# Summing the squares for RMSNorm group by group inside the residual projections of a hybrid decoder layer

## The chip, the cores and the metric

One Trainium2 chip, eight cores; every core runs the same program on its own prompt row (2048 tokens) and 16 of the 128 sample rows (8 tokens each). The time is that of the slowest core, in device microseconds. Matrix products run in bf16 with f32 accumulation; the residual stream and the norms' scales are f32.

## What is computed

One decoder layer, in this order, with the residual x in f32:

```python
def _rms(x, g):
    xf = x.astype(jnp.float32)
    y = xf * lax.rsqrt(jnp.mean(xf * xf, axis=-1, keepdims=True) + EPS)
    return (y * g.astype(jnp.float32)).astype(x.dtype)

x = _swiglu_half(x, g_ffn1, w_ffn1_in, w_ffn1_out)
z = _rms(x, g_mix) @ w_mix_in
...
x = x + jnp.concatenate([p, cb * yc], axis=-1) @ w_mix_out
x = _cross_attn(x, g_xq, w_xq, w_xo, mem_k, mem_v)
x = _swiglu_half(x, g_ffn2, w_ffn2_in, w_ffn2_out)
y = _rms(x, g_final)
```

`_swiglu_half` adds half of a SwiGLU feed-forward (width 2816) of the normed x; the mix is four trailing-window means and four short convolutions; the attention has 4 heads over 256 memory tokens. So each of the four residual projections (FFN1 out, mix out, attention out, FFN2 out) is followed by an RMSNorm over the 1024 channels, the last of them the output norm.

## The kernel before

**Layout.** The residual `xT` is kept transposed: 128 partitions by 8 channel blocks by tokens. A core's tokens are worked in two passes. Pass 0 has prompt tokens 0 to 1023 and, in FFN1, the mix and the query projection, the 128 sample tokens; pass 1 has prompt tokens 1024 to 2047, and takes the sample tokens along in the attention's output projection, FFN2 and the output. A pass is cut into chunks (`subs`): chunk 0 and chunk 1 of 512 tokens, and, where the sample tokens are there, chunk S of 128. So FFN1 out and mix out have three chunks in pass 0 and two in pass 1, attention out and FFN2 out two in pass 0 and three in pass 1.

**A residual projection** (`proj_accum`). For each chunk and each of the 8 output blocks `o`, TensorE sums `kk` matmuls (8 in mix and attention, 6 in the last third of an FFN) in one PSUM bank, through `mm_group` (line 210), and DVE adds the bank to `xT` (line 347 with the factor 1/2 of the FFNs, line 351 without). FFN projections are done in three thirds, and only the last third passes `after`.

**The norm** (`norm_sub`, `norm_apply`). ACT squares all 8 blocks of a chunk in one instruction into `sq` (line 311); TensorE sums over the channels with 8 matmuls against a matrix of ones over 1024 (line 210, tile `ps<-sq,ones_n`); ACT takes Ln and Exp of the sum (lines 319 and 321); DVE scales the 8 blocks into the next stage's input `hT` or, for the output norm, into `scr` (line 327). `proj_accum` calls it through `after`, one chunk late: the norm of chunk 0 is written into the program behind the matmuls of chunk 1, and that of the last chunk right behind the one before it. `next_norm(gi)` is the callback between stages. `final_sub` is the one at the end of pass 1: norm, 32 transposes for a chunk of 512 (line 214), copies by ACT and DVE into `io` (lines 665 and 667), and an output DMA. In pass 0 the callback `aft` of FFN2 norms the outputs, transposes the staged tokens of pass 1 into `xT` (copies at lines 474 and 477) and norms those for FFN1; four output chunks follow as hooks in FFN1.

**Order.** Each engine runs its instructions in the order in which the Python code adds them. `Prog.add` notes for each operation which resources it reads and writes, and `emit` puts a semaphore wait ahead of an instruction wherever another engine's result or release is needed. `xT` is tracked by chunk and block (`XR(si, k)`), `sq` as one resource, the eight PSUM banks one by one, given out in turn by `nb()`. `mnT` and the memory's norm use `sq` once at the start, and the pool branch of the mix keeps its `DT` tiles in the same memory (lines 773 to 782). POOL issues the weight loads (line 257) into four slots, a load waiting for the slot's last reader; SP issues the token loads and the outputs. During FFN2 of pass 0 hooks run the sample tokens' attention between the pieces, with the K and V cache loads (`ck`, `cv`) on POOL's queue; two of the hooks run behind the two chunks of the last third (`sub_hook`).

**Lines named below:** 386 and 388 are the Silu and the product in an FFN piece; 731 is the history copy of the pool branch; 913 copies the queries out of PSUM; 932 is the Exp of the prompt's attention.

Of the kernel before, what the change touches and what calls it, by code (L numbers as in the profile page):

```python
# [9 lines left out]
ALU = mybir.AluOpType  # L10
# [106 lines left out]
def build_program(dbg_stage=None, skip=()):  # L117
# [78 lines left out]
    bank_ctr = [0]  # L196
    sg_ctr = [0]

    def nb():
        b = bank_ctr[0] % 8  # L200
        bank_ctr[0] += 1
        return b

    def BK(b):
        return ("ps", b)
# [99 lines left out]

    rs_ctr = [0]

    def norm_sub(src, sub, gi, dst):
        (si, c0, n) = sub
        xr = [XR(si, k) for k in range(8)]  # L310
        P.add("act", (lambda e: e.activation(out=sq[:, :, 0:n], in_=src[:, :, c0:c0 + n], func=AF.Square)),  # L311
              reads=xr, writes=["sq"])
        b = nb()
        mm_group(ps[b][:, 0:n], [(ones_n[:], sq[:, k, 0:n]) for k in range(8)], ["sq", "c_ones_n"], b)
# [21 lines left out]

    def proj_accum(blocks, subs, rhs_of, rhs_res_of, half_scale, kk=8, after=None, sub_hook=None):
        pending = []
        for (si, c0, n) in subs:
            for o in range(8):  # L340
                blk = blocks[o // 4]
                sv = slot_view_blk(blk, kk, 512)
                b = nb()
                mm_group(ps[b][:, 0:n], [(sv[:, k, (o % 4) * 128:(o % 4 + 1) * 128], rhs_of(si, c0, n, k)) for k in range(kk)],
                         wres(blk, 1) + rhs_res_of(si), b)
                if half_scale:
                    P.add("dve", (lambda e, b=b, o=o, c0=c0, n=n: e.scalar_tensor_tensor(  # L347
                        out=xT[:, o, c0:c0 + n], in0=ps[b][:, 0:n], scalar=0.5, in1=xT[:, o, c0:c0 + n], op0=ALU.mult, op1=ALU.add)),
                        reads=[BK(b), XR(si, o)], writes=[XR(si, o)])
                else:  # L350
                    P.add("dve", (lambda e, b=b, o=o, c0=c0, n=n: e.tensor_tensor(  # L351
                        out=xT[:, o, c0:c0 + n], in0=ps[b][:, 0:n], in1=xT[:, o, c0:c0 + n], op=ALU.add)),
                        reads=[BK(b), XR(si, o)], writes=[XR(si, o)])
            if sub_hook is not None:
                sub_hook()
            if after is not None:
                if pending:
                    after(pending.pop())
                pending.append((si, c0, n))
        if after is not None and pending:  # L360
            after(pending.pop())
# [144 lines left out]
    if "kv" not in skip:  # L506
        memT = scr[:, 0:2048].rearrange("p (k t) -> p k t", k=8)
        for mc in range(2):
            load_tokens(mem[mc * 128:(mc + 1) * 128, :], mc * 128, 0, dst3=memT, res_of=(lambda k: "R0"))
        if early_x:  # L510
            for tcn in range(8):
                load_tokens(x_p[tcn * 128:(tcn + 1) * 128, :], tcn * 128, tcn // 4)
            load_tokens(x_s[:, :], 1024, 2)
        mnT = scr_bf[:, 5632:5632 + 2048].rearrange("p (k t) -> p k t", k=8)
        if "kv_norm" not in skip:
            P.add("act", (lambda e: e.activation(out=sq[:, :, 0:256], in_=memT[:, :, :], func=AF.Square)), reads=["R0"], writes=["sq"])
            b = nb()
            mm_group(ps[b][:, 0:256], [(ones_n[:], sq[:, k, 0:256]) for k in range(8)], ["sq", "c_ones_n"], b)
            r = rstd[0]
            P.add("act", (lambda e, b=b, r=r: e.activation(out=r[:, 0:256], in_=ps[b][:, 0:256], func=AF.Ln, bias=EPS, scale=1.0)),  # L520
                  reads=[BK(b)], writes=[("rstd", 0)])
            P.add("act", (lambda e, r=r: e.activation(out=r[:, 0:256], in_=r[:, 0:256], func=AF.Exp, scale=-0.5)), reads=[("rstd", 0)], writes=[("rstd", 0)])
            for k in range(8):
                P.add("dve", (lambda e, k=k, r=r: e.scalar_tensor_tensor(
                    out=mnT[:, k, :], in0=memT[:, k, :], scalar=gains[:, 3, k:k + 1], in1=r[:, 0:256], op0=ALU.mult, op1=ALU.mult)),
                    reads=["R0", ("rstd", 0), "c_gains"], writes=["R2"])
# [148 lines left out]
    def final_sub(sub):  # L675
        final_norm(sub, 0)
        for tcn in range(sub[2] // 128):
            final_out_chunk(sub, tcn, cur_pass[0], 0)

    def next_norm(gi):  # L680
        def f(sub):
            r, rr, xr = norm_sub(xT, sub, gi, hT)
# [5 lines left out]
    for pss in range(2):  # L688
# [17 lines left out]
        if "mix" not in skip:  # L706
# [8 lines left out]
            def mkset(q):  # L715
                base = scr if q == 0 else scr2
                nm = ("R0", "R1", "R2") if q == 0 else ("Q0", "Q1", "Q2")
                A0_, S1_, S2_ = base[:, 0:1408], base[:, 1408:2816], base[:, 2816:4224]
                sv3 = lambda t_: t_[:, 1040:1040 + 368].rearrange("p (s r) -> p s r", s=16)
                return dict(A0=A0_, S1=S1_, S2=S2_, A0s=sv3(A0_), S1s=sv3(S1_), S2s=sv3(S2_), nm=nm,  # L720
                            DT=DTf_all[:, q * 2048:q * 2048 + 1152], dtr=("DT", q),
                            UGs=A0_[:, 1040:1040 + 160].rearrange("p (s r) -> p s r", s=16),
                            Ys=S1_[:, 1024:1152].rearrange("p (s t) -> p s t", s=16))
            sets = [mkset(0), mkset(1)]
# [25 lines left out]
            def poolB(g, S):  # L750
# [6 lines left out]
                for lvl in range(g + 1):  # L757
# [12 lines left out]
                    kstep *= 2  # L770
                sb_, ss_, sr_ = bufs[cur]
                DT, dtr, r0 = S["DT"], S["dtr"], S["nm"][0]
                P.add("dve", (lambda e: e.scalar_tensor_tensor(
                    out=DT[:, 0:1024], in0=sb_[:, 15:1039], scalar=1.0 / w, in1=A0[:, 15:1039], op0=ALU.mult, op1=ALU.subtract)),
                    reads=[sr_, r0], writes=[dtr])
                if pss == 0:
                    P.add("dve", (lambda e: e.tensor_tensor(out=tmp16[:, :], in0=sb_[:, 15:31], in1=invc[:, g, :], op=ALU.mult)),
                          reads=[sr_, "c_invc"], writes=["tmp16"])
                    P.add("dve", (lambda e: e.tensor_tensor(out=DT[:, 0:16], in0=tmp16[:, :], in1=A0[:, 15:31], op=ALU.subtract)),
                          reads=["tmp16", r0], writes=[dtr])  # L780
                if has_s:
# [174 lines left out]
        if "ffn2" not in skip:  # L956
            aft = final_sub if "final" not in skip else None
            if pss == 0 and preload_next:
                def aft(sub):
                    (si_, c0_, n_) = sub  # L960
                    if si_ == 0:
                        stage_loads(1)
                        final_norm(sub, 0)
                    else:
                        final_norm(sub, 1)
                        for sb_ in SUB_P:
                            staged_to_xT(sb_[0])
                            next_norm(0)(sb_)
# [99 lines left out]
```

How the kernel before makes its waits and increments, by code:

```python
    def emit(self, eng, handle, esem, dsem, final_wait=False):  # L89
        waited = {}
        for o in self.ops[eng]:
            for d in o.deps:
                if d.dma_key is not None:
                    sem = dsem[d.dma_key]
                    if d.dma_key in self.wait_all_keys:
                        val = 16 * self.dma_count[d.dma_key]
                    else:
                        val = 16 * d.dma_idx
                else:
                    sem = esem[d.eng]
                    val = d.sig_val
                key = id(sem)
                if waited.get(key, 0) < val:
                    handle.wait_ge(sem, val)
                    waited[key] = val
                    WAIT_COUNT[eng] = WAIT_COUNT.get(eng, 0) + 1
            ins = o.fn(handle)
            if o.dma_key is not None:
                ins.then_inc(dsem[o.dma_key], 16)
            elif o.signal:
                ins.then_inc(esem[eng], 1)
        if final_wait:
            for k, cnt in self.dma_count.items():
                handle.wait_ge(dsem[k], 16 * cnt)
```

## Time and profile before

| what | us |
|---|---|
| three runs: median (lowest to highest) | 1805.35 (1685.03 to 1924.25) |
| the profiled execution | 1682.07 |
| its span on the slowest core, first to last instruction | 1680.5 |
| spans of the eight cores | 1667.7 to 1680.5 |
| TensorE busy (89% of the span) | 1495.0 |
| DVE busy (36%) | 611.9 |
| ACT busy (24%) | 410.4 |
| POOL busy (9%) | 158.0 |

The profile is of one execution, on its slowest core. Matmuls are pipelined and their ends are modelled, so that TensorE's busy share isn't its share of peak. "Idle before" is the time an engine stood still ahead of an instruction, with what ended it; where several waits end together the one named may not be the one that counted. The granted clock is 1.00 at 2.4 GHz and 0.50 at 1.2 GHz; its mean over the span is 0.946 on this core.

### The profile page before, as it was taken

Reading aid. Unit: us, or ns where it says so; the run is one execution under the profiler, and the core shown is the slowest. Engines: PE = TensorE matmul, PEld = TensorE weight load, DVE = VectorE, ACT = ScalarE, POOL = GpSimd, SP = SyncE. Lnnn points to the kernel's source line nnn. Section 1 sums busy time; section 2 is a strip of 40 time slices with the busy share of each in tenths; the row PEclk is TensorE's granted clock in tenths of the full one; section 3 lists DMA queues with packets and bytes.
Section 4 is the critical chain, followed back from the end, with each engine's and each line's share of the span. In section 5 each row is a group of like instructions: output and inputs, shape, how many; then the busy total and the mean of one; then the engine's idle time right before and its main releaser. Section 6 shows DMA issues by size and latency. Waiting matters only on the chain.

```text
span 1680.5 us, 23126 instructions; the slowest of 8 cores (1667.7 to 1680.5 us)
## 1 busy us (share of the span) xinstructions
PE 1495.0 (89%) x8516; PEld 751.5 (45%) x8516; DVE 611.9 (36%) x1046; ACT 410.4 (24%) x631; POOL 158.0 (9%) x191
## 2 busy tenths in 40 slices
PE   4699999976989889999976999997798889999994
PEld 3255555533444345545543444442343345454544
DVE  1412323265642442324254232325553352322235
ACT  1421010133124333231333201013213431011122
POOL 1011100110100012212110010111000000010000
PEclk9699999987999999999987999998999989999997
DMA  9259444442543169896990666543253333373402
GB/s 209 48 76 172 61 69 61 67 43 19 79 79 43 27 88 138 119 156 105 152 199 13 113 102 96 73 63 38 30 91 50 51 51 51 50 101 51 64 1 113
DMA packets 175179, 135.02 MB, mean 80 GB/s; under 512 B 29485, under 2 KB 160685, under 8 KB 175070
## 3 DMA queue, kind: packets, MB, share of 16 engines
q0 software_dynamic: 167344, 111.29, 49.1%
q1 hardware_dynamic: 7726, 22.26, 3.8%
q8 instruction: 71, 1.16, 0.3%
q14 instruction: 38, 0.31, 0.1%
HBM read 233.21 MB, written 11.60 MB: 146 GB/s over the span
## 4 chain that ended last, share of the span: by engine, by line
PE 82%; DVE 6%; ACT 5%; DMA 4%; issue 3%; DVEq 0%; SPq 0%; ACTq 0%; POOLq 0%
PE ps L210 79%; PE ps L214 3%; DVE hT L327 2%; ACT sq L311 1%; DVE scr L762 1%; DMA scr<-ck 1%; ACT ET L932 1%; DVE scr L327 1%; DMA scr<-cv 1%; DVE scr L836 1%; DMA io<-x_p 1%; DMA io<-x_s 1%; DMA io<-st_pool 1%; ACT rstd L937 1%; ACT rstd L319 0%
## 5 line engine op out<-in xcount | busy, mean ns | idle before, releaser
L210 PE MATMUL ps<-hT,wsl 128*128 128x512 bf16 (+1 forms) x4736 | 903.3, 353 | 5.8 <-DVE scr L731 5.1
L210 PEld LDWEIGHTS ps<-hT,wsl 128*128 128x128 bf16 x4736 | 430.8, 99 | 470.4 <-issue 32.0
L210 PE MATMUL ps<-U,wsl 128*128 128x512 bf16 (+1 forms) x2080 | 390.7, 350 | 6.0 <-DVE U L847 6.0
L388 DVE TENSOR_TENSOR U<-ps,sg 128x512 bf16<-128x512 f32 (+1 forms) x220 | 134.2, 611 | 486.5 <-PE ps L210 449.8
L210 PEld LDWEIGHTS ps<-U,wsl 128*128 128x128 bf16 x2080 | 187.3, 98 | 204.1 <-issue 13.0
L386 ACT ACTIVATE sg<-ps 128x512 f32<-128x512 f32 (+1 forms) x220 | 117.1, 533 | 602.4 <-PE ps L210 595.9
L347 DVE SCALAR_TENSOR_TENSOR xT<-ps,xT 128x512 f32<-128x512 f32 (+1 forms) x240 | 145.1, 610 | 171.5 <-PE ps L210 167.6
L210 PE MATMUL ps<-sq,ones_n 128*128 128x512 bf16 (+2 forms) x208 | 62.0, 462 | 77.5 <-ACT sq L311 40.5
L327 DVE SCALAR_TENSOR_TENSOR hT<-xT,gains_sb,rstd 128x512 bf16<-128x512 f32 (+1 forms) x160 | 94.6, 665 | 64.9 <-ACT rstd L321 64.9
L311 ACT ACTIVATE sq<-xT 128x4096 bf16<-128x4096 f32 (+1 forms) x25 | 77.4, 3096 | 103.0 <-DVE xT L351 58.4
L210 PEld LDWEIGHTS ps<-sq,ones_n 128*128 128x128 bf16 x208 | 22.6, 121 | 112.0 <-issue 103.6
L351 DVE TENSOR_TENSOR xT<-ps,xT 128x512 f32<-128x512 f32 (+1 forms) x80 | 47.6, 608 | 68.2 <-PE ps L210 68.2
L257 POOL DMA_DIRECT2D wsl<-w_f1i x44 | 38.6, 882 | 302.4 <-PE ps L210 270.2
L257 POOL DMA_DIRECT2D wsl<-w_f2i x44 | 38.6, 885 | 246.4 <-PE ps L210 246.4
L943 DVE TENSOR_TENSOR hT<-ps,rstd 128x512 bf16<-128x512 f32 x32 | 20.6, 686 | 85.2 <-ACT rstd L938 85.2
L214 PE MATMUL ps<-identf,io 128*128 128x128 f32 (+2 forms) x100 | 20.6, 377 | 27.5 <-DMA io<-st_pool 12.5
L319 ACT ACTIVATE rstd<-ps 128x512 f32<-128x512 f32 (+1 forms) x25 | 13.3, 533 | 111.2 <-PE ps L210 111.2
L214 PE MATMUL ps<-identf,scr 128*128 128x128 f32 x136 | 22.9, 336 | 18.6 <-DVE scr L327 18.6
L257 POOL DMA_DIRECT2D wsl<-w_mi x26 | 22.8, 892 | 154.8 <-PE ps L210 154.8
L214 PEld LDWEIGHTS ps<-identf,scr 128*128 128x128 f32 x136 | 21.3, 179 | 21.5 <-issue 20.2
L214 PEld LDWEIGHTS ps<-identf,io 128*128 128x128 f32 (+2 forms) x100 | 16.7, 200 | 31.0 <-issue 30.7
L816 DVE TENSOR_TENSOR scr<-ps,sg 128x512 f32<-128x512 f32 x16 | 11.1, 692 | 50.6 <-PE ps L210 48.6
(118 smaller groups left out, 634.6 us busy)
## 6 DMA issues: line engine op xcount, KB each, us to landing
wsl<-w_f1i POOLq DMA_DIRECT2D x44, 512.0 KB, 10.3
wsl<-w_f2i POOLq DMA_DIRECT2D x44, 512.0 KB, 10.0
wsl<-w_f1o POOLq DMA_DIRECT2D x8, 1024.0 KB, 10.3
scr<-ck POOLq DMA_DIRECT2D x16, 512.0 KB, 9.3
scr<-cv POOLq DMA_DIRECT2D x16, 512.0 KB, 7.4
wsl<-w_f2o POOLq DMA_DIRECT2D x8, 1024.0 KB, 13.7
y_p<-io SPq DMA_DIRECT2D x16, 512.0 KB, 3.5
wsl<-w_mi POOLq DMA_DIRECT2D x24, 256.0 KB, 5.8
```

The costliest lines, as they stand in the source:

```text
L210: P.add("pe", (lambda e, l=l, r=r, i=i: e.matmul(out_ap, lhsT=l, rhs=r, start=(i == 0), stop=(i == n - 1))), reads=reads, writes=[BK(b)])
L214: P.add("pe", (lambda e: e.transpose(out_ap, in_ap, ident_ap)), reads=reads + ["c_identf", "c_identb"], writes=[BK(b)])
L257: batch.append(P.add("pool", (lambda e, dst=dst, src=src: e.dma_start(out=dst, in_=src.rearrange("(k p) n -> p k n", p=128))), writes=[("w ...
L311: P.add("act", (lambda e: e.activation(out=sq[:, :, 0:n], in_=src[:, :, c0:c0 + n], func=AF.Square)), reads=xr, writes=["sq"])
L327: P.add("dve", (lambda e, k=k: e.scalar_tensor_tensor(out=dst(k, c0, n), in0=src[:, k, c0:c0 + n], scalar=gains[:, gi, k:k + 1], in1=r[:, ...
L347: P.add("dve", (lambda e, b=b, o=o, c0=c0, n=n: e.scalar_tensor_tensor(out=xT[:, o, c0:c0 + n], in0=ps[b][:, 0:n], scalar=0.5, in1=xT[:, o ...
L351: P.add("dve", (lambda e, b=b, o=o, c0=c0, n=n: e.tensor_tensor(out=xT[:, o, c0:c0 + n], in0=ps[b][:, 0:n], in1=xT[:, o, c0:c0 + n], op=AL ...
L386: P.add("act", (lambda e: e.activation(out=s_[:, 0:n], in_=ps[bg][:, 0:n], func=AF.Silu)), reads=[BK(bg)], writes=[("sg", sgi)])
L388: P.add("dve", (lambda e: e.tensor_tensor(out=U[:, jl, c0:c0 + n], in0=ps[bu][:, 0:n], in1=s_[:, 0:n], op=ALU.mult)), reads=[BK(bu), ("sg" ...
L762: P.add("dve", (lambda e, srcb=srcb, dstb=dstb, lo=lo, kstep=kstep: e.tensor_tensor(out=dstb[:, lo:1039], in0=srcb[:, lo:1039], in1=srcb[: ...
L836: P.add("dve", (lambda e, yv=yv, uf=uf, kk_=kk_, d=d: e.scalar_tensor_tensor(out=yv, in0=uf(d), scalar=cw[:, kk_ * 4 + j:kk_ * 4 + j + 1], ...
L943: P.add("dve", (lambda e, bo=bo, c=c, c0=c0, n=n, r=r: e.tensor_tensor(out=hT[:, c, c0:c0 + n], in0=ps[bo][:, 0:n], in1=r[:, 0:n], op=ALU. ...
```

## The change

`proj_accum`, where it has a callback, now squares each output block as soon as DVE has added it (a Square of one block, 512 or 128 columns, on ACT), and issues the ones-matmul of that block on TensorE two groups later, into a bank (`bss`) that is taken for the chunk before its groups and pinned so that `nb()` passes over it. The ones-matmuls still open at the end of a chunk are issued there, ahead of the hook and the callback. The callback gets the bank, and `norm_sub` then begins at Ln and unpins the bank after Exp. Norms elsewhere (at the start, the memory's, and FFN1's of pass 1) stay as they were. `sq` is tracked in eight parts, and `DT` now counts as three of them.

```diff
+    pinned = set()
+
     def nb():
-        b = bank_ctr[0] % 8
-        bank_ctr[0] += 1
-        return b
+        while True:
+            b = bank_ctr[0] % 8
+            bank_ctr[0] += 1
+            if b not in pinned:
+                return b
...
+    SQ_ALL = [("sq", o_) for o_ in range(8)]
+
+    def norm_sub(src, sub, gi, dst, bss=None):
...
+        if bss is None:
+            P.add("act", (lambda e: e.activation(out=sq[:, :, 0:n], in_=src[:, :, c0:c0 + n], func=AF.Square)),
+                  reads=xr, writes=SQ_ALL)
+            b = nb()
+            mm_group(ps[b][:, 0:n], [(ones_n[:], sq[:, k, 0:n]) for k in range(8)], SQ_ALL + ["c_ones_n"], b)
+        else:
+            b = bss
...
+        if bss is not None:
+            pinned.discard(bss)
...
     def proj_accum(blocks, subs, rhs_of, rhs_res_of, half_scale, kk=8, after=None, sub_hook=None):
         pending = []
+        inc = after is not None and INC_NORM
         for (si, c0, n) in subs:
+            bss = None
+            if inc:
+                bss = nb()
+                pinned.add(bss)
+            ssq = []
+
+            def ss_mm(o_, bss=bss, n=n):
+                P.add("pe", (lambda e: e.matmul(ps[bss][:, 0:n], lhsT=ones_n[:], rhs=sq[:, o_, 0:n], start=(o_ == 0), stop=(o_ == 7))),
+                      reads=[("sq", o_), "c_ones_n"], writes=[BK(bss)])
             for o in range(8):
...
+                if inc:
+                    P.add("act", (lambda e, o=o, c0=c0, n=n: e.activation(out=sq[:, o, 0:n], in_=xT[:, o, c0:c0 + n], func=AF.Square)),
+                          reads=[XR(si, o)], writes=[("sq", o)])
+                    ssq.append(o)
+                    if len(ssq) > 2:
+                        ss_mm(ssq.pop(0))
+            while ssq:
+                ss_mm(ssq.pop(0))
             if sub_hook is not None:
                 sub_hook()
             if after is not None:
                 if pending:
-                    after(pending.pop())
-                pending.append((si, c0, n))
+                    after(*pending.pop())
+                pending.append(((si, c0, n), bss))
...
-                            DT=DTf_all[:, q * 2048:q * 2048 + 1152], dtr=("DT", q),
+                            DT=DTf_all[:, q * 2048:q * 2048 + 1152], dtr=("sq", q * 4), dtr_all=[("sq", q * 4 + z_) for z_ in range(3)],
...
-                def aft(sub):
+                def aft(sub, bss=None):
                     (si_, c0_, n_) = sub
                     if si_ == 0:
                         stage_loads(1)
-                        final_norm(sub, 0)
+                        final_norm(sub, 0, bss=bss)
                     else:
-                        final_norm(sub, 1)
+                        final_norm(sub, 1, bss=bss)
```

`next_norm`, `final_norm` and `final_sub` pass `bss` on in the same way.

## Rows read from the trace of the kernel before

**Rows 1.** page: head, and the chain that ended last by engine

```profile
span 1680.5 us, 23126 instructions; the slowest of 8 cores (1667.7 to 1680.5 us)
...
PE 82%; DVE 6%; ACT 5%; DMA 4%; issue 3%; DVEq 0%; SPq 0%; ACTq 0%; POOLq 0%
```

**Rows 2.** page's costliest groups (TensorE); tile view of sq (ACT)

```profile
L210 PE MATMUL ps<-sq,ones_n 128*128 128x512 bf16 (+2 forms) x208 | 62.0, 462 | 77.5 <-ACT sq L311 40.5
...
L311 ACT ACTIVATE sq<-xT x25: 1040/3601/3617, 52.7 to 1669.4; 128x4096 bf16<-128x4096 f32 x20, 128x1024 bf16<-128x1024 f32 x5
```

**Rows 3.** timeline: start, duration, instruction, [idle before]; mix to attention, pass 1

```profile
1268.77 1.89 PE L210 MATMUL ps<-sq,ones_n 128*128 128x512 bf16 x8
...
1270.75 0.60 ACT L319 ACTIVATE rstd<-ps 128x512 f32<-128x512 f32 x1 [11.13 <-PE ps L210]
...
1272.17 5.39 DVE L327 SCALAR_TENSOR_TENSOR hT<-xT,gains_sb,rstd 128x512 bf16<-128x512 f32 x8 [2.44 <-ACT rstd L321]
1275.83 3.57 PE L210 MATMUL ps<-sq,ones_n 128*128 128x512 bf16 x8 [5.17 <-DVE hT L327]
1279.19 13.14 PE L210 MATMUL ps<-hT,wsl 128*128 128x512 bf16 x55
...
1282.29 0.60 ACT L913 ACTIVATE U<-ps 128x512 bf16<-128x512 f32 x1 [1.47 <-PE ps L210]
```

**Rows 4.** timeline: FFN1 to mix, pass 1

```profile
1146.37 1.89 PE L210 MATMUL ps<-sq,ones_n 128*128 128x512 bf16 x8
1146.71 0.69 DVE L347 SCALAR_TENSOR_TENSOR xT<-ps,xT 128x512 f32<-128x512 f32 x1 [0.60 <-PE ps L210]
...
1151.06 5.39 DVE L327 SCALAR_TENSOR_TENSOR hT<-xT,gains_sb,rstd 128x512 bf16<-128x512 f32 x8 [3.67 <-ACT rstd L321]
...
1165.33 7.03 PE L210 MATMUL ps<-hT,wsl 128*128 128x512 bf16 x24 [5.13 <-DVE scr L731]
```

**Rows 5.** timeline: FFN2 of pass 0 to FFN1 of pass 1

```profile
852.91 0.54 PE L210 MATMUL ps<-ETs,scr 128*128 128x8 bf16 x16 [2.71 <-DMA scr<-cv]
...
869.77 5.39 DVE L327 SCALAR_TENSOR_TENSOR scr<-xT,gains_sb,rstd 128x512 f32<-128x512 f32 x8 [2.39 <-ACT rstd L321]
...
878.37 5.39 DVE L327 SCALAR_TENSOR_TENSOR scr<-xT,gains_sb,rstd 128x512 f32<-128x512 f32 x8 [3.21 <-ACT rstd L321]
```

**Rows 6.** timeline: FFN1 to mix, pass 0 (three chunks)

```profile
359.74 1.67 DVE L347 SCALAR_TENSOR_TENSOR xT<-ps,xT 128x128 f32<-128x128 f32 x8
...
365.08 7.49 DVE L327 SCALAR_TENSOR_TENSOR hT<-xT,gains_sb,rstd 128x512 bf16<-128x512 f32 x16 [3.68 <-ACT rstd L321]
```

**Rows 7.** timeline: mix to attention, pass 0 (three chunks)

```profile
497.00 1.66 DVE L351 TENSOR_TENSOR xT<-ps,xT 128x128 f32<-128x128 f32 x8
...
504.41 1.91 PE L210 MATMUL ps<-hT,wsl 128*128 128x512 bf16 x4
```

**Rows 8.** timeline: the end of pass 1, chunks 1 and S

```profile
1651.79 2.06 DVE L347 SCALAR_TENSOR_TENSOR xT<-ps,xT 128x128 f32<-128x128 f32 x8
...
1658.25 5.39 DVE L327 SCALAR_TENSOR_TENSOR scr<-xT,gains_sb,rstd 128x512 f32<-128x512 f32 x8 [4.40 <-ACT rstd L321]
...
1669.36 1.05 ACT L311 ACTIVATE sq<-xT 128x1024 bf16<-128x1024 f32 x1
...
1671.26 0.28 ACT L319 ACTIVATE rstd<-ps 128x128 f32<-128x128 f32 x1 [0.85 <-PE ps L210]
...
1672.04 2.19 DVE L327 SCALAR_TENSOR_TENSOR scr<-xT,gains_sb,rstd 128x128 f32<-128x128 f32 x8 [1.78 <-ACT rstd L321]
```

**Rows 9.** two idles (timeline) and their stretches (windows: busy by engine, PEclk, DMA)

```profile
548.74 0.59 PE L210 MATMUL ps<-ET,ones 128*128 128x512 bf16 x2 [1.26 <-ACT ET L932]
...
503.00:585.00 82.00, 73.26 (x381) 34.34 (x382) 25.37 (x44) 34.18 (x60) 3.49 (x4) 0.98 0.28 39
...
728.17 1.62 PE L214 MATMUL ps<-identb,scr 128*128 128x128 bf16 x16 [1.79 <-DMA scr<-ck]
...
728.00:732.00 4.00, 3.83 (x22) 2.36 (x23) 0.85 (x2) 1.20 (x2) 1.58 (x2) 0.57 1.15 165
```

More of the change, by code:

```diff
@@ L19 @@
 SAME_ENG_WAW = False
+INC_NORM = True
 WAIT_COUNT = {}
@@ L306, in build_program @@
     rs_ctr = [0]
-    def norm_sub(src, sub, gi, dst):
+    SQ_ALL = [("sq", o_) for o_ in range(8)]
+    def norm_sub(src, sub, gi, dst, bss=None):
         (si, c0, n) = sub
         xr = [XR(si, k) for k in range(8)]
[L311 to L314, printed above, removed]
+        if bss is None:
[5 more added lines that the diff above has]
+            b = bss
         ri = rs_ctr[0] % 2
@@ L357, in proj_accum @@
                 if pending:
-                    after(pending.pop())
-                pending.append((si, c0, n))
+                    after(*pending.pop())
+                pending.append(((si, c0, n), bss))
         if after is not None and pending:
-            after(pending.pop())
+            after(*pending.pop())
     def ffn(tag, gi, subs, hooks=None, prenormed=False, after=None, pre_last=None, blk_hooks=None):
@@ L515, in build_program @@
         if "kv_norm" not in skip:
-            P.add("act", (lambda e: e.activation(out=sq[:, :, 0:256], in_=memT[:, :, :], func=AF.Square)), reads=["R0"], writes=["sq"])
+            P.add("act", (lambda e: e.activation(out=sq[:, :, 0:256], in_=memT[:, :, :], func=AF.Square)), reads=["R0"], writes=SQ_ALL)
             b = nb()
-            mm_group(ps[b][:, 0:256], [(ones_n[:], sq[:, k, 0:256]) for k in range(8)], ["sq", "c_ones_n"], b)
+            mm_group(ps[b][:, 0:256], [(ones_n[:], sq[:, k, 0:256]) for k in range(8)], SQ_ALL + ["c_ones_n"], b)
             r = rstd[0]
@@ L645, in build_program, with final_norm @@
     yT3b = scr2[:, 0:4096].rearrange("p (k t) -> p k t", k=8)
-    def final_norm(sub, which=0):
+    def final_norm(sub, which=0, bss=None):
         ybuf = yT3 if which == 0 else yT3b
         yres = ["R0", "R1", "R2"] if which == 0 else ["Q0", "Q1", "Q2"]
-        r, rr, xr = norm_sub(xT, sub, 5, None)
+        r, rr, xr = norm_sub(xT, sub, 5, None, bss=bss)
         norm_apply(xT, sub, 5, (lambda k, c0_, n_: ybuf[:, k, 0:n_]), r, rr, xr, (lambda si_: yres))
@@ L673, in final_out_chunk, with final_sub @@
         P.add("sp", (lambda e, i=i, dst=dst: e.dma_start(out=dst, in_=io[i][:, :])), reads=[("io", i)], dma_key=f"io{i}")
-    def final_sub(sub):
-        final_norm(sub, 0)
+    def final_sub(sub, bss=None):
+        final_norm(sub, 0, bss=bss)
         for tcn in range(sub[2] // 128):
@@ L680, in next_norm, with f @@
     def next_norm(gi):
-        def f(sub):
-            r, rr, xr = norm_sub(xT, sub, gi, hT)
+        def f(sub, bss=None):
+            r, rr, xr = norm_sub(xT, sub, gi, hT, bss=bss)
             norm_apply(xT, sub, gi, (lambda k, c0, n: hT[:, k, c0:c0 + n]), r, rr, xr, (lambda si: [("hT", si)]))
@@ L772, in poolB @@
                 DT, dtr, r0 = S["DT"], S["dtr"], S["nm"][0]
+                dtw = S["dtr_all"]
                 P.add("dve", (lambda e: e.scalar_tensor_tensor(
                     out=DT[:, 0:1024], in0=sb_[:, 15:1039], scalar=1.0 / w, in1=A0[:, 15:1039], op0=ALU.mult, op1=ALU.subtract)),
-                    reads=[sr_, r0], writes=[dtr])
+                    reads=[sr_, r0], writes=dtw)
                 if pss == 0:
@@ L779, in poolB @@
                     P.add("dve", (lambda e: e.tensor_tensor(out=DT[:, 0:16], in0=tmp16[:, :], in1=A0[:, 15:31], op=ALU.subtract)),
-                          reads=["tmp16", r0], writes=[dtr])
+                          reads=["tmp16", r0], writes=dtw)
                 if has_s:
@@ L783, in poolB @@
                         out=DT[:, 1024:1152].rearrange("p (s t) -> p s t", s=16), in0=ss_[:, :, 15:23], scalar=1.0 / w, in1=A0s[:, :, 15:23],
-                        op0=ALU.mult, op1=ALU.subtract)), reads=[sr_, r0], writes=[dtr])
+                        op0=ALU.mult, op1=ALU.subtract)), reads=[sr_, r0], writes=dtw)
             def poolC(g, S):
@@ L789, in poolC @@
                     b = nb()
-                    mm_group(ps[b][:, 0:n], [(poolw[:, g, :], DT[:, c0:c0 + n])], [dtr, "c_poolw"], b)
+                    mm_group(ps[b][:, 0:n], [(poolw[:, g, :], DT[:, c0:c0 + n])], S["dtr_all"] + ["c_poolw"], b)
                     P.add("act", (lambda e, b=b, c0=c0, n=n: e.activation(out=U[:, g, c0:c0 + n], in_=ps[b][:, 0:n], func=AF.Copy,
@@ L962, in aft @@
                         stage_loads(1)
-                        final_norm(sub, 0)
+                        final_norm(sub, 0, bss=bss)
                     else:
-                        final_norm(sub, 1)
+                        final_norm(sub, 1, bss=bss)
                         for sb_ in SUB_P:
```

## Prediction

> **What bounds the kernel now.** I read the page first, then its chain of waits, then the timeline around each place where the changed code runs. TensorE is the bound: the chain that ends last is TensorE for 82% of a span of 1680.5 us, DVE and ACT hold 6% and 5% [rows 1]. An edit is therefore worth only what it takes out of TensorE's idle time, or puts there. The ones-matmuls that sum the squares are 208 instructions, 62 us busy, and TensorE sat idle 77.5 us before them; the big Square that feeds 20 of the 25 norms takes 3.6 us [rows 2]. That is the time at stake: under 5% of the span, spread over the norms, and the change touches 20 of the 25.
>
> The profiled execution took 1682.07 us, 1.6 us more than its span. The three runs have a median of 1805.35, but the lowest is 1685.03, 0.2% from the profiled one. My sum is made against the profiled execution and my forecast is for an execution like it.
>
> **The pattern today.** The timeline shows a plain hand-over, from mix to attention in pass 1 (two chunks of 512). TensorE ends chunk 1 at 1268.77 and runs the ones-matmuls of chunk 0 (1.89 us); then Ln and Exp of chunk 0, which with their hand-overs take 1272.17 - 1270.75 = 1.42 us; DVE scales chunk 0 in 5.39 us. ACT meanwhile squares chunk 1 whole, TensorE idles 5.17 us for it, sums it at the half clock (8 matmuls in 3.57 us, against 1.89) and starts attention at 1279.19 [rows 3].
>
> **What is added: a flush.** After each of the 8 output groups comes a 512-column Square, and its ones-matmul is issued two groups later. A group takes 6 or 8 matmuls of 0.216 us, 1.3 to 1.73 us. From the end of a group to its ones-matmul: 0.33 us until DVE starts its add, which takes 0.69 (the last matmul gives way to the next at 1146.37, the add starts at 1146.71 [rows 4]), 0.10 to ACT, a Square estimated at 0.62, 0.14 back to TensorE: 1.88 us. (0.60 is what a 512-column ACT copy takes [rows 3]; an eighth of the 3.6 us Square would be 0.45.) Two groups are at least 2.6 us, so inside a chunk the ones-matmuls wait for nothing. The last one, though, is flushed at once: two others cover 0.43 of the 1.88 us, so TensorE idles 1.45 us at the end of each chunk. Bounds: 1.28 with the Square at 0.45; 1.65 if ACT's hand-over is as long as DVE's 0.33. In the middle of a projection this is new; before, TensorE went straight into the next chunk. There are 8 projections with a first chunk that is not the last; in FFN2 of pass 0 the stall hides under a wait for a cv load that already idles TensorE 2.71 us [rows 5]. So 7 x 1.45 = 10.2 us lost. The ones-matmuls themselves are as many as before, so moving them costs nothing; ACT does 160 small Squares for 20 large or small ones, about 1.3 us more per chunk (8 x 0.62 against 3.6), under a TensorE that works 10 to 14 us on it. Banks: one or two of eight are pinned; a bank is asked for again six groups later, long after its add. No DMA is moved. The extra waits of the mix stage's DT writes are for sums read long before, and cost nothing.
>
> **What it gives at the eight hand-overs.** ACT's order now holds the last Square of chunk 1 ahead of chunk 0's Ln, so chunk 0's norm isn't earlier: its Ln starts 1.81 us after chunk 1's last matmul where it started 1.98 after. Gain 0.17. What goes is the second big Square and the second sum.
>
> - Two chunks, next stage needs only chunk 0 for its first 14 us (attention in pass 1 [rows 3], FFN2 in pass 0). TensorE could start when chunk 0 is scaled: 1272.17 - 0.2 + 5.39 + 0.14 = 1277.5 instead of 1279.19, 1.7 us. But the clock: today the half-clock penalty is paid by the eight sums that vanish (1.7 us) and by attention's first matmuls (55 took 13.14, 1.26 over 55 x 0.216). All 2.9 us would now fall on attention. Net 0 to 1.3; I take 0.3, twice: 0.6. The wait that is late next is DVE's scaling.
> - FFN1 to mix, pass 1: mix needs chunk 1 after 8 matmuls. Today DVE scales chunk 0 from 1151.06 and TensorE gets chunk 1 at 1165.33 [rows 4]; now chunk 1's scaling follows directly, 1151.06 - 0.17 + 2 x 5.39 + 0.14 = 1161.8. Gain 3.5.
> - FFN2 pass 0 to FFN1 pass 1: DVE's second scaling starts at 878.37; it would start at 869.77 - 0.2 + 5.39 = 875.0, and the copies of the next tokens, their norms and FFN1 stand behind it [rows 5]. Gain 3.4.
> - Three chunks, the last of 128 (four hand-overs). Here something is added: chunk S's adds stand on DVE behind chunk 0's scaling (359.74 [rows 6]). Today TensorE runs all eight groups of S early. Now it stops after three groups, since the first ones-matmul of S needs the first add. In mix to attention of pass 0 that add comes at 497.00 [rows 7]; 0.21 add, 0.10, 0.28 Square (as Ln of 128 columns [rows 8]), 0.14: 497.73. Then five groups and four sums between them at the half clock (a quarter of the 3.57 / 8 of [rows 3] is 0.11 for 128 columns: 44 x 0.11 = 4.9) to 502.6, and about 1.0 for the last flush: attention starts at 503.6 instead of 504.41. Gain 0.8, up to 1.8 since its first four matmuls now took 1.91 at the half clock [rows 7]; I take 1.3. The same for attention to FFN2 in pass 1: together 2.6.
> - FFN1 to mix, pass 0: the same stop, and mix needs chunks 1 and S at once. Chunk 1's Ln now stands on ACT behind S's Squares: 359.74 + 0.73 + 34 x 0.11 + 1.0 puts the last sum at 365.2, and Ln and Exp (1.42) the start of chunk 1's scaling at 366.6, where it was 365.08 [rows 6]. Loss 1.5, or 3 with matmuls still at the half clock: I take 2.5. POOL's loads that wait for S's last matmul (weights of mix, xo and FFN2) go out up to 10 us later, but are used over 30 us on.
> - The end: S's first add at 1651.79, 0.73, five groups at the full clock (34 x 0.06), 1.0 for the flush, 1.42: chunk 1's scaling starts at 1657.0 instead of 1658.25. Chunk S's Ln then follows ACT's last copies at once, 1.25 before the 1669.36 at which its Square stood; with the 0.78 from Ln to scaling, S is scaled at 1668.9, or 1669.1 after DVE's own copies, and not at 1672.04 [rows 8]. Gain 2.9.
>
> **Sum:** 0.6 + 3.5 + 3.4 + 2.6 - 2.5 + 2.9 = 10.5 gained, 10.2 lost: 1682.07 - 0.3, rounded **1682 us**. With the bounds of the terms (stalls 9.0 to 11.6, hand-overs 8.3 to 14.5) it is 1677 to 1685; with a few us of scatter, as the cores of this one execution differ from 1667.7 to 1680.5 [rows 1], 1674 to 1690 is the forecast's own range.
>
> **The rivals.** First, slower: the new stalls pull TensorE's clock down. The trace speaks on both sides. In attention of pass 0 TensorE idles 0.9 to 1.26 us every 3 us and the granted clock stays at 0.98 of full; but after one idle of 1.79 us among tiny matmuls it fell to 0.57 over the next four us, that is, half for most of them [rows 9]. If each of the 7 stalls costs the 2.9 us of a cold start, it is 7 x 2.9 = 20 us: 1702. It decides if 1.45 us of idle is enough; if the half clock then stayed for a whole chunk (10.4 us of matmuls more, 7 times 73), it would be 1755.
> The Trainium skill has a rule on this side ("TensorE: Matmul & The Clock Gate", A second HAM failure mode: psum-queue depth-cycling): small idle times between groups of matmuls, often repeated, make the clock gate go to and fro. By it the time would be this rival's 1702; the attention row speaks against it.
>
> Second, faster: TensorE goes on as soon as the sum is done. Then the 5.17 + 3.57 us of [rows 3], less 1.9 for the flush, about 6.8, would go at eight places: 54 us, 1628. Against it: the next matmul reads the scaled chunk, and DVE's 5.39 us begin no earlier.
> The Trainium skill leans this way ("Perfetto Trace Analysis", Optimizing Scalar/DVE Operations): where ACT isn't full but makes bubbles elsewhere, splitting an instruction may let work finish sooner. Here the split bubble gives way to DVE's scaling, by the rows.
>
> Third, the small gain: the flush is cheaper or the chunk stalls are made good by POOL, DMA or DVE waits later in the stage, as at the cv load. Then the 10.5 us stand: 1672.
>
> Fourth, the change doesn't do what it says: if Squares queue on ACT so that the chain exceeds two groups, TensorE waits at every group. With 0.7 us slack used up and 0.3 more, 128 groups cost 38 us: 1720. ACT is idle over 11 us before today's Squares in these stretches, so little speaks for it.
>
> **Chances.** Forecast (1674 to 1690) 0.60; third 0.17; clock 0.15, a fifth of it in its long form; second 0.04; fourth 0.04. The range reaches out to the third and most of the way to the clock case: 1666 to 1700. A measurement of this kernel can tell about 2%, 34 us. Faster by more: the second, 0.03. Slower by more: the long clock and the fourth, 0.05. Within: 0.92.
>
> **What would show it.** In the changed profile: 160 Squares of 512 or 128 columns near 0.6 and 0.3 us; TensorE idle 1.3 to 1.65 us at the end of each chunk, nothing inside; Ln of chunk 0 about 1.8 us after the last matmul; chunk 1's scaling directly behind chunk 0's; three groups of S, then a stop until DVE's first add. Wrong would be: the granted clock at half after a flush, stalls inside chunks, or a next stage that starts without waiting for DVE.

## The result, and the profile after

The changed kernel takes 1693.7 us (median of ten runs) against 1680.67 for the kernel before in the same comparison: ratio 1.0078, 95% interval 1.0063 to 1.0092. It is slower by 13 us. The median of 1805.35 shown above came from three runs of which two were disturbed; the ratio leaves such runs out. My 1682 said no change; the time lies inside the range of 1666 to 1700, but the direction is clear and I had not seen it. The profiled execution took 1691.66.

The page of the changed kernel, head and the chain by engine (answers to [rows 1]):

```profile
span 1690.0 us, 23449 instructions; the slowest of 8 cores (1681.2 to 1690.0 us)
...
PE 82%; DVE 8%; ACT 5%; issue 3%; DMA 2%; DVEq 0%; SPq 0%; ACTq 0%
```

TensorE's share of the chain is what it was; DVE's went from 6% to 8%: the scalings are now waited for, as forecast. The costliest groups of the same page (busy, mean ns, idle before and what ended it), which answer to [rows 2]:

```profile
L215 PE MATMUL ps<-hT,wsl 128*128 128x512 bf16 (+1 forms) x4736 | 908.1, 354 | 24.2 <-DVE hT L339 22.4
...
L377 ACT ACTIVATE sq<-xT 128x512 bf16<-128x512 f32 (+1 forms) x160 | 89.5, 564 | 186.2 <-DVE xT L373 109.5
...
L360 PE MATMUL ps<-sq,ones_n 128*128 128x512 bf16 (+1 forms) x160 | 55.3, 355 | 41.5 <-ACT sq L377 41.1
...
L215 PE MATMUL ps<-sq,ones_n 128*128 128x512 bf16 (+2 forms) x48 | 16.8, 523 | 36.9 <-ACT sq L319 35.1
```

Before, TensorE sat idle 77.5 us ahead of the ones-matmuls. Added up along its timeline, 45.9 of that stood ahead of the 160 that the change touches and 31.6 ahead of the other 48. Now the 160 (line 360) still wait 41.5 us, so only 4.4 were saved there, and the 48 (line 215) wait 36.9, 5.3 more. Nearly all of these 5.3 stand ahead of one sum of FFN1's norm in pass 1, in the timelines before and after:

```profile
890.00 3.57 PE L210 MATMUL ps<-sq,ones_n 128*128 128x512 bf16 x8 [8.72 <-ACT sq L311]
...
892.95 3.57 PE L215 MATMUL ps<-sq,ones_n 128*128 128x512 bf16 x8 [13.80 <-ACT sq L319]
```

Together it is 78.4 where it was 77.5. And the first matmuls of the next stage now wait 24.2 us, nearly all for DVE's scaling; on the page of before the same group waited 5.8:

```profile
L210 PE MATMUL ps<-hT,wsl 128*128 128x512 bf16 (+1 forms) x4736 | 903.3, 353 | 5.8 <-DVE scr L731 5.1
```

The idle time moved; it didn't go. With as many matmuls as before, TensorE's idle time in the span grew from 185.5 us (1680.5 less 1495.0 busy) to 198.6 (1690.0 less 1491.4).

Now the hand-over of [rows 3], mix to attention in pass 1, in the timeline of the changed kernel (start, duration, instruction, idle before):

```profile
1244.30 5.34 PE L215 MATMUL ps<-U,wsl 128*128 128x512 bf16 x24 [2.30 <-DVE U L878]
...
1259.19 0.59 PE L360 MATMUL ps<-sq,ones_n 128*128 128x512 bf16 x2
1259.46 0.69 DVE L373 TENSOR_TENSOR xT<-ps,xT 128x512 f32<-128x512 f32 x1 [1.25 <-PE ps L215]
1260.25 0.63 ACT L377 ACTIVATE sq<-xT 128x512 bf16<-128x512 f32 x1 [1.32 <-DVE xT L373]
1261.02 0.38 PE L360 MATMUL ps<-sq,ones_n 128*128 128x512 bf16 x1 [1.24 <-ACT sq L377]
1261.24 5.34 PE L215 MATMUL ps<-U,wsl 128*128 128x512 bf16 x24
...
1266.42 0.38 PE L360 MATMUL ps<-sq,ones_n 128*128 128x512 bf16 x1
1266.63 1.89 PE L215 MATMUL ps<-U,wsl 128*128 128x512 bf16 x8
...
1276.13 0.59 PE L360 MATMUL ps<-sq,ones_n 128*128 128x512 bf16 x2
...
1277.78 0.58 ACT L329 ACTIVATE rstd<-ps 128x512 f32<-128x512 f32 x1
1278.01 0.38 PE L360 MATMUL ps<-sq,ones_n 128*128 128x512 bf16 x1 [1.29 <-ACT sq L377]
...
1279.18 10.69 DVE L339 SCALAR_TENSOR_TENSOR hT<-xT,gains_sb,rstd 128x512 bf16<-128x512 f32 x16 [2.09 <-ACT rstd L331]
...
1284.71 7.51 PE L215 MATMUL ps<-hT,wsl 128*128 128x512 bf16 x28 [6.32 <-DVE hT L339]
```

Each piece is as forecast: the flush idles TensorE 1.24 us (plus the tail of the matmul before it), ACT's Ln starts 1.65 us after the last group, DVE scales both chunks in one run of 16, attention starts 8.58 us after the last group where it started 10.42 after it. What I left out is the stretch before the last group. Chunk 1 runs from 1261.24 to 1276.13, 14.89 us; its 64 matmuls alone are 13.82. The difference is the five ones-matmuls now between its groups. Chunk 0 takes 16.94, of which 1.73 are eight ones-matmuls and 1.4 the flush. So the last group comes 4.2 us later and the hand-over is 1.84 us shorter.

### The profile page after: what moved, and what is told of

The parts are those of the page before. It is cut to its first block, busy times and chain, and to the rows that moved or that the text cites. A ratio compares the mean times of both kernels' runs of the same rounds, so it can differ in the third digit from the quotient of the medians.

```text
span 1690.0 us, 23449 instructions; the slowest of 8 cores (1681.2 to 1690.0 us)
## 1 busy us (share of the span) xinstructions
PE 1491.4 (88%) x8516; PEld 752.2 (45%) x8516; DVE 612.9 (36%) x1046; ACT 437.0 (26%) x771; POOL 158.1 (9%) x191
## 4 chain that ended last, share of the span: by engine, by line
PE 82%; DVE 8%; ACT 5%; issue 3%; DMA 2%; DVEq 0%; SPq 0%; ACTq 0%
PE ps L215 78%; PE ps L219 3%; DVE hT L339 2%; PE ps L360 1%; DVE scr L792 1%; DVE scr L339 1%; ACT sq L319 1%; ACT sq L377 1%; ACT ET L963 1%; DVE scr L867 1%; DMA io<-x_s 1%; DMA io<-x_p 1%; DMA io<-mem 1%; ACT rstd L968 0%; DMA io<-st_pool 0%
## 5 line engine op out<-in xcount | busy, mean ns | idle before, releaser
L215 PE MATMUL ps<-hT,wsl 128*128 128x512 bf16 (+1 forms) x4736 | 908.1, 354 | 24.2 <-DVE hT L339 22.4
L215 PE MATMUL ps<-U,wsl 128*128 128x512 bf16 (+1 forms) x2080 | 403.8, 351 | 6.1 <-DVE U L878 5.3
L377 ACT ACTIVATE sq<-xT 128x512 bf16<-128x512 f32 (+1 forms) x160 | 89.5, 564 | 186.2 <-DVE xT L373 109.5
L360 PE MATMUL ps<-sq,ones_n 128*128 128x512 bf16 (+1 forms) x160 | 55.3, 355 | 41.5 <-ACT sq L377 41.1
L373 DVE TENSOR_TENSOR xT<-ps,xT 128x512 f32<-128x512 f32 (+1 forms) x80 | 48.5, 610 | 92.2 <-PE ps L215 83.4
L215 PE MATMUL ps<-sq,ones_n 128*128 128x512 bf16 (+2 forms) x48 | 16.8, 523 | 36.9 <-ACT sq L319 35.1
L360 PEld LDWEIGHTS ps<-sq,ones_n 128*128 128x128 bf16 x160 | 16.3, 102 | 65.7 <-issue 53.4
L219 PE MATMUL ps<-identf,io 128*128 128x128 f32 (+2 forms) x100 | 21.2, 389 | 26.7 <-DMA io<-st_pool 12.4
L219 PEld LDWEIGHTS ps<-identf,io 128*128 128x128 f32 (+2 forms) x100 | 17.6, 207 | 29.9 <-issue 29.6
L944 ACT ACTIVATE U<-ps 128x512 bf16<-128x512 f32 x32 | 19.1, 597 | 42.2 <-PE ps L215 42.2
## 6 DMA issues: line engine op xcount, KB each, us to landing
wsl<-w_f1i POOLq DMA_DIRECT2D x44, 512.0 KB, 10.8
```

The source lines that it names most:

```text
L215: P.add("pe", (lambda e, l=l, r=r, i=i: e.matmul(out_ap, lhsT=l, rhs=r, start=(i == 0), stop=(i == n - 1))), reads=reads, writes=[BK(b)])
L219: P.add("pe", (lambda e: e.transpose(out_ap, in_ap, ident_ap)), reads=reads + ["c_identf", "c_identb"], writes=[BK(b)])
L360: P.add("pe", (lambda e: e.matmul(ps[bss][:, 0:n], lhsT=ones_n[:], rhs=sq[:, o_, 0:n], start=(o_ == 0), stop=(o_ == 7))), reads=[("sq", o_ ...
L377: P.add("act", (lambda e, o=o, c0=c0, n=n: e.activation(out=sq[:, o, 0:n], in_=xT[:, o, c0:c0 + n], func=AF.Square)), reads=[XR(si, o)], w ...
L944: P.add("act", (lambda e, b=b, o=o, c0=c0, n=n: e.activation(out=U[:, o, c0:c0 + n], in_=ps[b][:, 0:n], func=AF.Copy)), reads=[BK(b)], wri ...
```

## The experiments

All times are medians; the ratio is to the kernel before in the same runs. All sums at the end, the two versions with late sums and the early norm rest on four or five runs each, the others on ten or eleven.

| kernel | us | ratio (95% interval) |
|---|---|---|
| the change | 1693.7 | 1.0078 (1.0063 to 1.0092) |
| bookkeeping alone | 1679.54 | 0.9991 (0.9980 to 1.0001) |
| flush carried into the next chunk | 1681.67 | 1.0014 (1.0004 to 1.0024) |
| chunk S as before | 1685.18 | 1.0031 (1.0020 to 1.0041) |
| chunk 1's sums at its end | 1686.52 | 1.0004 (0.9962 to 1.0047) |
| all sums at the chunk's end | 1668.22 | 0.9928 (0.9910 to 0.9945) |
| Squares early, sums late | 1661.46 | 0.9890 (0.9869 to 0.9911) |
| the same, first sums in the stream | 1665.87 | 0.9914 (0.9896 to 0.9931) |
| early norm | 1641.1 | 0.9766 (0.9745 to 0.9787) |

**The flush carried on.** The two sums still open go behind the next chunk's first two groups.

```diff
-                    ssq.append(o)
-                    if len(ssq) > 2:
-                        ss_mm(ssq.pop(0))
-            while ssq:
-                ss_mm(ssq.pop(0))
+                    ssq.append((ss_mm, o))
+                    if carry:
+                        f_, o_ = carry.pop(0)
+                        f_(o_)
+                    elif len(ssq) > 2:
+                        f_, o_ = ssq.pop(0)
+                        f_(o_)
...
+            if (si, c0, n) == subs[-1]:
+                while ssq:
...
+            carry = ssq
```

> The two sums that are still open at the end of a chunk are carried into the next chunk's first two groups; only the last chunk of a projection flushes. The changed kernel took 1694 us against 1681 before. Theory A (the sums are the loss: some 13 ones-matmuls of 0.216 us per hand-over moved from TensorE's idle time into its busy stream, 22 us in all, beside 10 us of flush stalls): only the stalls go, 7 x 1.45 = 10 us, so 1684 us, still not faster than before. Rival F (the flush stalls alone are the loss, and the sums cost nothing as the prediction had it): with them gone the 10.5 us of gains are left, 1670 us.

Measured: 1681.67, a ratio 0.0064 lower than the change, 10.8 us. The stalls between chunks were priced rightly (10.2), and removing them doesn't make the change a gain. Rival F, in which they are the whole loss, falls by 12 us. The groups of its page show the rest of the wait:

```profile
L361 PE MATMUL ps<-sq,ones_n 128*128 128x512 bf16 (+1 forms) x160 | 56.5, 355 | 29.6 <-ACT sq L378 29.5
```

41.5 has become 29.6: what is left are the flushes of the last chunks and the stops in chunk S.

**Squares early, sums late.** Chunk 1's Squares go to a second buffer (in `scr2`), and the eight sums run in `norm_sub`, at their old place.

```diff
+            sqb = sq2 if si == 1 else sq
...
-                    ssq.append(o)
-                    if len(ssq) > 2:
-                        ss_mm(ssq.pop(0))
-            while ssq:
-                ss_mm(ssq.pop(0))
...
         else:
-            b = bss
+            sqb, sqr = bss
+            b = nb()
+            for o_ in range(8):
+                P.add("pe", (lambda e, o_=o_: e.matmul(ps[b][:, 0:n], lhsT=ones_n[:], rhs=sqb[:, o_, 0:n], start=(o_ == 0), stop=(o_ == 7))),
+                      reads=sqr(o_) + ["c_ones_n"], writes=[BK(b)])
```

> The Squares stay group by group (chunk 1's in a second buffer), but the eight sums of a chunk run where they ran before the change, behind the next chunk's matmuls, and nothing is flushed. Theory A: stalls (10 us) and the 13 sums per hand-over (22 us, less the 1.9 us by which chunk 0's Ln again waits for its own sums, partly) leave the stream: 1664 to 1669 us, faster than before by about 0.8%. Rival F: only the 10 us of stalls go, 1684 us.

Measured: 1661.46, 1.1% faster than before, below theory A's range and 22 us below rival F's. The same 160 Squares and the same 160 sums as in the change, with the sums issued elsewhere in TensorE's program, are 32 us apart. These 32 us hold the flush stalls and the stop in chunk S too, which also go here. The timeline of its hand-over from mix to attention in pass 1 shows how:

```profile
1254.69 0.38 PE L216 MATMUL ps<-U,wsl 128*128 128x512 bf16 x1
1254.91 1.89 PE L328 MATMUL ps<-sq,ones_n 128*128 128x512 bf16 x8
1256.84 1.89 PE L328 MATMUL ps<-scr,ones_n 128*128 128x512 bf16 x8
1256.89 0.60 ACT L334 ACTIVATE rstd<-ps 128x512 f32<-128x512 f32 x1 [0.30 <-PE ps L328]
1263.85 11.39 PE L216 MATMUL ps<-hT,wsl 128*128 128x512 bf16 x42 [5.12 <-DVE hT L342]
```

Both chunks' sums run back to back at full clock (1.89 us each; the second took 3.57 in [rows 3]), and chunk 1's no longer waits, since its Squares are done. TensorE would have to wait for DVE's scaling in any case, so chunk 1's eight cost nothing there, and chunk 0's next to nothing: its Ln starts 1.98 us after the last group, behind them, and in the change, without them, it started 1.65 after it, behind ACT's last Square. Attention starts 8.94 us after the last group, and that group isn't delayed.

**Chunk S as before.** Only chunks 0 and 1 are squared group by group.

```diff
+            inc = after is not None and INC_NORM and si < 2
             if inc:
```

> Chunk S (128 tokens) is normed as before the change, with one Square and eight sums behind its matmuls; chunks 0 and 1 as in the change. Theory B (TensorE's stop in chunk S and ACT's order, with chunk 1's Ln behind S's Squares, cost time at the four three-chunk hand-overs): mix gets chunk 1 some 5 us earlier in pass 0, attention and FFN2 start some 3 us earlier each: 1683 us (8 to 12 less than the change). If S's order isn't on the path: 1694.

Measured: 1685.18, 0.0047 or 7.9 us less than the change. The stop in chunk S is on the path. The timeline from FFN1 to mix in pass 0, first in the changed kernel, with the stop (to be set beside [rows 6]):

```profile
362.95 0.68 DVE L369 SCALAR_TENSOR_TENSOR xT<-ps,xT 128x128 f32<-128x128 f32 x3
...
363.84 0.27 PE L360 MATMUL ps<-sq,ones_n 128*128 128x128 bf16 x1 [6.39 <-ACT sq L377]
...
364.87 0.29 DVE L369 SCALAR_TENSOR_TENSOR xT<-ps,xT 128x128 f32<-128x128 f32 x1 [1.24 <-PE ps L360]
...
365.31 0.31 ACT L377 ACTIVATE sq<-xT 128x128 bf16<-128x128 f32 x1 [1.22 <-DVE xT L369]
...
368.51 0.58 ACT L329 ACTIVATE rstd<-ps 128x512 f32<-128x512 f32 x1
...
369.92 7.49 DVE L339 SCALAR_TENSOR_TENSOR hT<-xT,gains_sb,rstd 128x512 bf16<-128x512 f32 x16 [1.78 <-ACT rstd L331]
```

and then with S as before:

```profile
362.08 1.67 DVE L370 SCALAR_TENSOR_TENSOR xT<-ps,xT 128x128 f32<-128x128 f32 x8
363.67 7.48 DVE L339 SCALAR_TENSOR_TENSOR hT<-xT,gains_sb,rstd 128x512 bf16<-128x512 f32 x16
```

DVE gets three of S's adds, then waits for TensorE's next groups one by one; chunk 1's scaling begins 6.97 us after S's first add. Without the stop all eight adds stand ready and the scaling follows 1.59 us after the first. In the kernel before it was 5.34. This hand-over carries most of it: from the last Silu of FFN1 to the pool branch's last copy into `U`, the mean of the eight cores was 83.5 us before, 89.5 with the change and 83.4 with S as before. So 6.0 of the change's 13 us were lost in this one place.

**All sums at the chunk's end.** The lag of two groups is dropped.

```diff
                     ssq.append(o)
-                    if len(ssq) > 2:
-                        ss_mm(ssq.pop(0))
             while ssq:
```

> The sums aren't lagged by two groups: all eight of a chunk are issued at the chunk's end. Then seven of them (1.5 us) cover most of the 1.88 us from the last group to the last sum, so the stall shrinks from 1.45 to about 0.4, and the last chunk's sums no longer stand ahead of its last matmul. Theory A: 7 x 1.08 = 7.6 us of stall and 5 x 0.216 x 8 = 8.6 us of sums go: 1678 us. Rival F: the stalls alone, 1686 us.

Measured: 1668.22, 10 us lower than I expected. The sign is theory A's; the size is more. This edit also loosens the stop in chunk S, which the expectation forgot: in the hand-over from FFN1 to mix in pass 0 seven of S's adds now come in one run, and chunk 1's scaling begins 4.04 us after the first, not 6.97.

```profile
366.36 1.62 DVE L369 SCALAR_TENSOR_TENSOR xT<-ps,xT 128x128 f32<-128x128 f32 x7
...
370.40 7.49 DVE L339 SCALAR_TENSOR_TENSOR hT<-xT,gains_sb,rstd 128x512 bf16<-128x512 f32 x16 [1.78 <-ACT rstd L331]
```

7.6 + 8.6 + the 7.9 of the experiment before are 24.1, and the measured ratio is 0.0150 lower than the change's, 25.2 us. Two deleted lines turn the change from 0.8% slower to 0.7% faster. The wait before the 160 ones-matmuls on its page:

```profile
L360 PE MATMUL ps<-sq,ones_n 128*128 128x512 bf16 (+1 forms) x160 | 37.6, 359 | 4.8 <-ACT sq L377 4.5
```

4.8 us, where it was 41.5.

**Chunk 1's sums at its end,** everything else as in the change, for the price of the place alone.

```diff
-                    if len(ssq) > 2:
+                    if len(ssq) > 2 and si != 1:
```

> The change with one edit: chunk 1's sums aren't lagged by two groups but all issued at the chunk's end; chunks 0 and S keep the lag, the flush and TensorE's stop. Theory A: the chunk's last group ends 5 x 0.216 = 1.08 us earlier, and the last sum still comes 1.88 us behind that group, so each of eight hand-overs starts 1.08 us earlier: 8.6 us, 1685 us against the change's 1694. Rival (the place of a sum costs nothing): 1694 us.

Measured: 1686.52, 7.2 us below the change by the medians. The ratio of 1.0004 would make it 12.4, but two of the runs of the kernel before took 1700 and 1703 us here and pull it down (hence its wide interval); against their median, 1681.63, the ratio is 1.0029 and the difference 8.2 us. So it is 7 to 8 us, near the 8.6 forecast, and the rival's 1694 falls.

**The first sums back in the stream.** The late-sum version, with the sums of a chunk that isn't the last issued after the next chunk's second group.

```diff
+                    if o >= 1 and pending and not isinstance(pending[0][1], int):
+                        (psub, (psqb, psqr)) = pending.pop()
+                        pb = nb()
+                        pinned.add(pb)
+                        pn = psub[2]
+                        mm_group(ps[pb][:, 0:pn], [(ones_n[:], psqb[:, k_, 0:pn]) for k_ in range(8)],
+                                 [x_ for k_ in range(8) for x_ in psqr(k_)] + ["c_ones_n"], pb)
+                        pending.append((psub, pb))
```

> The late-sum version (1661.5 us) with one thing put back: the eight sums of a chunk that isn't the last are issued inside the next chunk, after its second group, when their Squares are long done, so without a stall. Theory A (a sum in the busy stream costs its 0.216 us, in the idle time of a hand-over nothing): the chunk ends 8 x 0.216 = 1.73 us later and chunk 0's Ln starts 1.81 instead of 1.98 us behind it, so 1.56 us at each of eight hand-overs, and about 1 us more at the four with a chunk S, which is too short to hide the last Square: 1674 to 1678 us. Rival (only waits cost, moved sums nothing): 1661 us.

Measured: 1665.87, 4.4 us above the late-sum version, not 12 to 16, and the two intervals overlap. So chunk 0's sums cost about a third of their own 13.8 us there; by the intervals it may be anything from nothing to some 9 us. Theory A is too simple at this point. The traces show where, as means of the eight cores against the late-sum version. In pass 1 the price is there: 74.2 us from the last Silu of FFN1 to the pool branch's last copy into `U`, where it was 71.6, and 109.2 from there to the last copy of the queries, where it was 106.8. The same two stretches of pass 0, which have a chunk S, didn't get longer: 83.1 for 83.6 and 115.5 for 116.1. Why not stays open. Its hand-over from mix to attention in pass 1, on another core:

```profile
1255.50 1.89 PE L331 MATMUL ps<-scr,ones_n 128*128 128x512 bf16 x8 [1.77 <-ACT scr L379]
...
1262.20 28.17 PE L216 MATMUL ps<-hT,wsl 128*128 128x512 bf16 x117 [4.81 <-DVE hT L345]
```

**Bookkeeping alone.** The changed kernel with its switch off.

```diff
-INC_NORM = True
+INC_NORM = False
```

> The changed kernel with its switch off: one Square and eight sums as before, but sq tracked in eight parts and the DT tiles counted as three of them. Theory A: these waits cost nothing, 1680 us, as before. If they do cost: some of the 13 us.

Measured: 1679.54, as before. The finer tracking of `sq` and the new waits of the `DT` tiles cost nothing.

**Early norm.** FFN1's, the mix's and the attention's output projections take chunk S first, and put a chunk's sums, Ln, Exp and scalings inside the next chunk. FFN2's stay those of the late-sum version.

```diff
+        order = [u for u in subs if u[0] == 2] + [u for u in subs if u[0] < 2]
...
+                if o == 1 and tasks:
+                    todo = finish(*tasks.pop())
+                elif o >= 2:
+                    for _ in range(2):
+                        if todo:
+                            todo.pop(0)()
```

> In FFN1, mix and attention output projections, chunk S goes first, and each chunk's sums, Ln, Exp and scaling are issued inside the next chunk (after its second group, two scalings per group from then), so that only the last chunk's norm is left at the hand-over; FFN2's two hand-overs are those of the late-sum version. Theory: the sums stay in the stream (1.73 us a chunk), but the next stage starts on chunk 0 without waiting for DVE's 5.39 us: attention and FFN2 start some 6 us earlier than in the late-sum version (four hand-overs), the mix some 3 to 5 (two, since it needs chunk 1 after 1.7 us): 1661 - 24 - 8 = 1630 us. If DVE's scalings between its adds hold up TensorE by the banks instead: 1655 or more.

Measured: 1641.1, 2.3% faster than the kernel before and 3.1% faster than the change; 11 us short of the 1630 expected. Its hand-over from mix to attention in pass 1:

```profile
1243.74 3.40 PE L216 MATMUL ps<-U,wsl 128*128 128x512 bf16 x15
1248.91 1.89 PE L216 MATMUL ps<-scr,ones_n 128*128 128x512 bf16 x8 [1.77 <-ACT scr L431]
1250.64 11.60 PE L216 MATMUL ps<-hT,wsl 128*128 128x512 bf16 x52
```

TensorE waits 1.77 us for the last Square, sums in 1.89 and goes straight into attention, some 3.6 us after the last group, where the kernel before needed 10.42. Most of the missing 11 us are at the mix, which was to start 3 to 5 us earlier in each pass: by the same stretches, 82.7 us in pass 0 and 74.0 in pass 1 against 83.6 and 71.6 in the late-sum version, it gained nothing. From mix to attention in pass 1 the 6 us came (100.5 against 106.8). Why the mix doesn't gain stays open.

## Why the prediction was wrong

**The step that failed** is "The ones-matmuls themselves are as many as before, so moving them costs nothing". Their count is the same, but before the change they ran behind chunk 1's last group: chunk 1's 3.57 us while DVE scaled, where TensorE had to wait anyway, and chunk 0's 1.89 us ahead of its Ln ([rows 3]), where the split Squares now put ACT's last Square, so that their going makes the Ln only 0.33 us earlier (1.65 us after the last group instead of 1.98). The change moves 13 of the 16 ahead of chunk 1's last group, where TensorE is the bound and each takes 0.216 us. I counted the time of their departure as a gain at each hand-over, measured from the last group, and took that last group to come when it came before, but for the flush. At full price, 13 x 0.216 = 2.8 us at each of eight hand-overs, the term that the sum put at nothing would be 22 us and the sum 1704. Measured, it is some 13: of the 32 us by which the late-sum version beats the change, the stalls and the stop in chunk S have 10.8 and 7.9.

**How the loss divides,** by the ratios of the single edits: the flush stalls 10.8 us, the stop in chunk S 7.9, chunk 1's five sums 7 to 8, chunk 0's sums about 4 (by the reversed edit). These are some 30, and the late-sum version stands 0.0188 or 31.6 below the change. So the account closes if single edits may be added up, with chunk 0's sums much cheaper than their own 14 us. Against the kernel before, the early Squares are worth 18.5 us (the late-sum version); less the stop they are 10.6, where my hand-overs gave 10.5; less the stalls and the sums, 13 us are lost. That 10.6 and 10.5 agree so well is luck in part: from FFN1 to mix in pass 0, for one, the late-sum version gains nothing (83.6 us against 83.5).

**Right:** the flush (1.45 forecast; 1.24 of idle beside the matmul's tail on the timeline, 10.8 us in all against 10.2); no stalls inside the 512-column chunks (groups of six follow each other every 1.51 us, 1.295 and one sum); Squares at 0.63 and 0.31; attention 8.58 us after the last group (8.7 forecast); chunk 1's scaling right behind chunk 0's; the stop in S, whose first add to chunk 1's scaling takes 6.97 us where I had worked out 6.86. I had the length of the stop right in the hand-over from FFN1 to mix, and yet I booked the other three with S as gains, since I compared with the kernel before and not with an S left alone.

**Off in size:** the cold start. I let attention pay 2.9 us after its wait; its first 28 matmuls took 7.51 us, 1.46 over 28 x 0.216. In the late-sum version it paid 2.3 (42 in 11.39 us).

**The rivals.** The clock: the mean granted clock of the two dies was 0.949 and 0.948 before and is after:

```profile
die 0 (median of its cores): 1689.3 us, clock 0.948
die 1 (median of its cores): 1685.7 us, clock 0.950
```

It didn't fall, and behind chunk 0's flush at 1261.02 the next 24 matmuls took 5.34 us, where 24 x 0.216 is 5.18: full clock. So the stalls of 1.2 to 1.5 us cost about what they last. By the rule of the Trainium skill that I weighed there ("TensorE: Matmul & The Clock Gate", A second HAM failure mode: psum-queue depth-cycling) it would have gone to and fro; with one such idle a chunk this trace doesn't show that. The second rival, TensorE going on once the sum is done, fell as argued: 24.2 us of waiting for DVE stand where the sums' waits were. The rule of the Trainium skill that stood beside it ("Perfetto Trace Analysis", Optimizing Scalar/DVE Operations) holds in the late-sum version, where the Squares are split and the sums stay where they were: 1.1% faster. The third, 1672 without the stalls, falls with the carried flush, which took them out and measured 1681.67. The fourth didn't occur: there are no stalls inside the chunks.

## What to carry to other kernels

Work that runs in the bound engine's own waiting time is free, and moving it ahead of the wait can make it cost its full length, as chunk 1's five sums did: before moving an instruction, ask what its engine would do at the old place without it. Where an engine runs in program order, a dependent instruction put between independent ones is a stop for all behind it (6.39 us in chunk S), so lag it far enough, or issue it where the engine waits anyway. When a gain is measured from some event ("so long after the last group"), check that the edit doesn't move that event.

## What was not expected of the hardware

The granted clock was higher in the versions that wait less, 0.955 and 0.957 by die in the late-sum version against 0.948 and 0.950 in the change, and in the hand-over the second set of sums then ran in 1.89 us instead of 3.57, since no wait stands ahead of it. A shorter wait wasn't a cheaper restart: in the rows shown, attention paid 2.3 us after 5.12 of waiting there and 1.46 after 6.32 in the change. Splitting a Square of 4096 columns in eight costs ACT 8 x 0.63 - 3.61 = 1.4 us, 0.2 us for each further instruction.
